# Modulation sums turned by transposes and one reduction, a weight split moved, fewer filler products

## The diff under test

The two small products per sum, each with a matrix `pick` that adds the quadrants, become one transpose of the whole 128x128 part for each of shift and scale; a reduction on VectorE, one for each group, then adds the four columns of each condition. The factor 0.5 that `pick` carried moves into the conditions, which now take two VectorE instructions. The split of the first key weight tile goes from before the first scaling of x to between the two VectorE instructions of the first h. `WARM_ON` goes from 8 to 5.

```diff
--- before.py
+++ after.py
@@ -70,7 +70,7 @@
 B_MOD, QUADS = 4, 4
 B_SUMS, B_FIRST = (0, 1, 2, 3), 3
 B_RSTD = 4
-WARM_UP, WARM_ON = 36, 8
+WARM_UP, WARM_ON = 36, 5
 B_TURN = (1, 2, 3)
 FIRST_K, FIRST_V = (7, 5, 0, 1), (6, 2, 3)
 COL_BANKS, TOK_BANKS = (0, 1, 2, 3), (4, 5, 6, 7)
@@ -155,7 +155,7 @@
     cols = sb("cols_sb", [P, NCOL])
     gate_col = sb("gate_col", [P, KT])
     scale1 = sb("scale1", [P, KT])
-    cond_tanh, pick = sb("cond_tanh", [P, 2 * KT]), sb("pick", [P, 2])
+    cond_tanh, mod_sums = sb("cond_tanh", [P, 2 * KT]), sb("mod_sums", [P, 2, 2, 2])
     gq = sb("gq_scaled", [P, 1])
     a_col, b_col = (sb(n, [P, 2, KT]) for n in ("a_col", "b_col"))
     minus_half, ones = sb("minus_half", [P, 16]), sb("ones", [P, 2])
...
@@ -292,11 +292,6 @@
 
     def group_of(j):
         return next(i for i, group in enumerate(GROUPED) if j in group)
-
-    def mod_places(j):
-
-        at = 4 * GROUPED[group_of(j)].index(j)
-        return banks[:, B_MOD, at:at + 2], banks[:, B_MOD, at + 2:at + 4]
 
     late_loads = ({t: NIN + HALF + k for k, t in enumerate(LATE_LOADS)}
                   | {t: NIN + KT + k for k, t in enumerate(LAST_LOADS)})
@@ -676,15 +671,10 @@
 
             def turn_mods(i):
 
-                if i == 0:
-                    pe.wait_ge(pick_made, 1)
                 pe.wait_ge(mods_taken, i + 1)
-                places = sorted(j % 3 for j in GROUPED[i])
-                for j in GROUPED[i]:
-                    for s in range(2):
-                        at = (2 * places.index(j % 3) + s) * P
-                        last = nc.tensor.matmul(mod_places(j)[s], mod_part[i % 2][:, at:at + P], pick[:],
-                                                start=True, stop=True)
+                for s in range(2 * len(GROUPED[i])):
+                    at = slice(s * P, (s + 1) * P)
+                    last = nc.tensor.transpose(banks[:, B_MOD, at], mod_part[i % 2][:, at], ident[:])
                 last.then_inc(mods_turned, 1)
 
             sum_mods(0)
@@ -1311,8 +1301,16 @@
 
             def make_cols(j):
 
-                dve.wait_ge(mods_turned, group_of(j) + 1)
-                shift, scale = mod_places(j)
+                i = group_of(j)
+                if j == GROUPED[i][0]:
+                    dve.wait_ge(mods_turned, i + 1)
+                    n = len(GROUPED[i])
+                    parts = banks[:, B_MOD, 0:2 * P * n].rearrange("p (s q c) -> p s c q", q=QUADS, c=P // QUADS)
+                    nc.vector.tensor_reduce(mod_sums[:, 0:n].rearrange("p n s c -> p (n s) c"), parts[:, :, 0:2, :],
+                                            AX.X, ALU.add).then_inc(mods_added, 1)
+                    dve.wait_ge(mods_added, i + 1)
+                place = sorted(other % 3 for other in GROUPED[i]).index(j % 3)
+                shift, scale = mod_sums[:, place, 0], mod_sums[:, place, 1]
                 nc.vector.tensor_scalar(b_col[:, :, j], shift, cols[:, C_SHIFT + j:C_SHIFT + j + 1], None, ALU.add)
                 nc.vector.tensor_scalar(a_col[:, :, j], scale, scale1[:, j:j + 1],
                                         cols[:, C_NORM + j:C_NORM + j + 1], ALU.add, ALU.mult).then_inc(cols_made, 1)
@@ -1338,6 +1336,8 @@
                 dve.wait_ge(cols_made, j + 1)
                 nc.vector.tensor_scalar(hf[j % 2][:], x_T[:, j], a_col[:, 0, j:j + 1], b_col[:, 0, j:j + 1],
                                         ALU.mult, ALU.add).then_inc(h_made, 1)
+                if j == 0:
+                    split_w(0)
                 dve.wait_ge(h_made, j + 1)
                 dve.wait_ge(h_rounded, j + 1)
                 nc.vector.tensor_tensor(act_lo[:, j, 0:FIRST * P], hf[j % 2][:], act_hi[:, j, 0:FIRST * P].bitcast(F32),
@@ -1349,14 +1349,10 @@
             dve.wait_ge(cond_tanhed, 1)
             dve.wait_ge(cond_cleared, 1)
             halves = lambda ap: ap.rearrange("p (c k) -> p c k", c=2)
-            nc.vector.scalar_tensor_tensor(out=cond_st[:, :, 0:2].rearrange("p k c -> p c k"), in0=halves(cond_tanh[:]),
-                                           scalar=1.0, in1=halves(cols[:, C_COND:C_COND + 2 * KT]), op0=ALU.add,
-                                           op1=ALU.mult).then_inc(cond_made, 1)
-            dve.wait_ge(ident_ready, 1)
-            nc.vector.tensor_reduce(pick[:], ident[:].rearrange("p (q c) -> p c q", q=QUADS)[:, 0:2, :], AX.X, ALU.add
-                                    ).then_inc(picked, 1)
-            dve.wait_ge(picked, 1)
-            nc.vector.tensor_scalar(pick[:], pick[:], 0.5, None, ALU.mult).then_inc(pick_made, 1)
+            nc.vector.tensor_scalar(cond_tanh[:], cond_tanh[:], 1.0, 0.5, ALU.add, ALU.mult).then_inc(cond_halved, 1)
+            dve.wait_ge(cond_halved, 1)
+            nc.vector.tensor_tensor(cond_st[:, :, 0:2].rearrange("p k c -> p c k"), halves(cond_tanh[:]),
+                                    halves(cols[:, C_COND:C_COND + 2 * KT]), ALU.mult).then_inc(cond_made, 1)
             dve.wait_ge(cols_in, 16)
             nc.vector.tensor_scalar(scale1[:], cols[:, C_SCALE:C_SCALE + KT], 1.0, None, ALU.add)
             nc.vector.tensor_scalar(gq[:], cols[:, C_GQ:C_GQ + 1], -DH ** -0.5, None, ALU.mult
@@ -1367,7 +1363,6 @@
             dve.wait_ge(first_summed, 1)
             nc.vector.tensor_scalar(x_meansq[:, 0:FIRST], banks[:, B_SUMS[0]:B_SUMS[-1] + 1, 0], 1.0 / D, EPS, ALU.mult, ALU.add
                                     ).then_inc(first_meaned, 1)
-            split_w(0)
             dve.wait_ge(consts_ready, 1)
             scale_x(0)
             for j in range(KT):
```

More of the change, by code:

```diff
@@ L230, in build_program @@
     ident_cleared, ident_ready, half_ready = sem("ident_cleared"), sem("ident_ready"), sem("half_ready")
[L231 to L234, removed]
+    consts_ready, cond_tanhed, cond_halved, cond_cleared, cond_made = (
+        sem(n) for n in ("consts_ready", "cond_tanhed", "cond_halved", "cond_cleared", "cond_made"))
+    mods_summed, mods_taken, mods_turned, mods_added, cols_made = (
+        sem(n) for n in ("mods_summed", "mods_taken", "mods_turned", "mods_added", "cols_made"))
     w_hi, w_split, w_split_pool, w_used = sem("w_hi"), sem("w_split"), sem("w_split_pool"), sem("w_used")
```

## The computation

```python
def ada_params(cond, w_ada, b_ada):
    mod = jax.nn.silu(cond) @ w_ada + b_ada
    shift, scale, gate = jnp.split(mod, 3, axis=-1)
    return shift[..., None, :], scale[..., None, :], gate[..., None, :]
...
shift, scale, gate = ada_params(c, w_ada[layer], b_ada[layer])
cshift, cscale, cgate = ada_params(c_ctx, w_ada[layer], b_ada[layer])
h = rms_norm(x, norm_g[layer]) * (1.0 + scale) + shift
hc = rms_norm(ctx, norm_g[layer]) * (1.0 + cscale) + cshift
z = h @ w_in[layer]
```

## The kernel as it stood

| | |
|---|---|
| measured time, two runs | 371.04 us median (370.4 and 371.68) |
| profiled execution | 370.86 us; span of the slowest core 369.1 us |
| spans of the cores | 366.6 to 369.1 us |
| TensorE busy | 356.4 us, 97% of the span |
| VectorE, ScalarE, GpSimd busy | 205.3, 168.6, 99.1 us |
| TensorE's share of the chain that ended last | 75% |
| all waits of TensorE for a result in the first 110 us | 2.0 us (start), 2.8 us (squares), 0.8 us (first low part of h) |

### Profiler output for the unedited kernel

One profiled execution on the slowest core, in us unless ns is written; L12 is line 12 of the kernel. 1 busy time (PEld: TensorE's weight loads), 2 busy tenths in 40 slices (PEclk: granted clock), 3 DMA queues, 4 the chain that ended last, 5 costly groups with the idle time before them and its releaser, 6 DMA issues.

```text
span 369.1 us, 6430 instructions; the slowest of 8 cores (366.6 to 369.1 us)
## 1 busy us (share of the span) xinstructions
PE 356.4 (97%) x2420; PEld 293.7 (80%) x2420; DVE 205.3 (56%) x454; ACT 168.6 (46%) x359; POOL 99.1 (27%) x95
## 2 busy tenths in 40 slices
PE   7699999999999999999999999999999989999996
PEld 7576678888888888888888888887787878788884
DVE  1465466575765635589524495535577788422422
ACT  3343236643545524536432833435587988511200
POOL 2100000423220111043532270004648799200000
PEclk9899999999999999999999999999999999999999
DMA  7998985159889075972719606434367786603022
GB/s 202 308 342 280 251 226 162 60 175 195 182 183 218 0 152 171 295 228 39 250 65 264 216 3 186 139 115 126 79 193 217 209 238 205 227 3 114 30 112 87
DMA packets 40543, 62.26 MB, mean 169 GB/s; under 512 B 17584, under 2 KB 22192, under 8 KB 39488
## 3 DMA queue, kind: packets, MB, share of 16 engines
q1 hardware_dynamic: 40512, 61.85, 57.7%
HBM read 57.29 MB, written 6.85 MB: 174 GB/s over the span
## 4 chain that ended last, share of the span: by engine, by line
PE 75%; issue 10%; POOL 8%; DMA 2%; DVE 2%; ACT 1%; SPq 0%; POOLq 0%; DVEq 0%; ACTq 0%
PE banks L320 21%; PE banks L322 21%; PE banks L321 21%; POOL bias L574 6%; DMA x_T<-x_first 2%; PE banks L673 2%; PE banks L883 2%; PE banks L718 2%; PE banks L633 2%; POOL w_a L557 1%; PE banks L860 1%; PE banks L823 1%; PE banks L846 1%; DVE squares_T L1324 1%; PE banks L686 1%
## 5 line engine op out<-in xcount | busy, mean ns | idle before, releaser
L320 PE MATMUL banks<-act_hi,w_a 128*128 128x512 f32 x160 | 63.5, 397 | 0.0
L322 PE MATMUL banks<-act_hi,w_a 128*128 128x512 f32 x160 | 62.3, 390 | 0.0
L321 PE MATMUL banks<-act_lo,w_a 128*128 128x512 f32 x160 | 62.3, 390 | 0.0
L1240 DVE TENSOR_TENSOR w_a<-w_raw,w_a 128x512 fp32r<-128x512 f32 x52 | 34.9, 701 | 40.1 <-ACT w_a L972 40.1
L972 ACT ACTIVATE w_a<-w_raw 128x512 fp32r<-128x512 f32 x64 | 38.5, 628 | 40.5 <-DMA w_raw<-weights 27.5
L320 PE MATMUL banks<-w_a,act_hi 128*128 128x512 f32 x96 | 38.5, 401 | 0.8 <-DVE act_lo L1343 0.8
L574 POOL TENSOR_TENSOR bias<-mask,bias 128x440 f32<-128x440 f32 x32 | 35.9, 1137 | 9.0 <-DMA bias<-bias_tables 9.0
L538 POOL TENSOR_TENSOR h_rstd<-h_meansq,minus_half 128x8 f32<-128x8 f32 x14 | 23.9, 1710 | 50.8 <-DVE h_meansq L1282 50.8
L321 PE MATMUL banks<-w_a,act_hi 128*128 128x512 f32 x96 | 37.5, 390 | 0.0
L322 PE MATMUL banks<-w_a,act_lo 128*128 128x512 f32 x96 | 37.4, 390 | 0.0
L320 PEld LDWEIGHTS banks<-act_hi,w_a 128*128 128x128 f32 x160 | 30.0, 188 | 6.7 <-issue 0.2
(11 more groups left out here) (136 smaller groups left out, 665.6 us busy)
## 6 DMA issues: line engine op xcount, KB each, us to landing
w_raw<-weights SPq DMA_DIRECT2D x72, 256.0 KB, 4.4
mod_blocks<-w_mod SPq DMA_DIRECT2D x8, 1024.0 KB, 9.7
bias<-bias_tables SPq DMA_DIRECT2D x32, 220.0 KB, 4.1
w_gate<-w_gate SPq DMA_DIRECT2D x8, 512.0 KB, 6.8
x_t<-x_rows SPq DMA_DIRECT2D x6, 512.0 KB, 6.7
x_cols<-x_columns SPq DMA_DIRECT2D x6, 512.0 KB, 5.6
v_win<-v_rows SPq DMA_DIRECT2D x12, 240.0 KB, 4.3
v_rows<-v_sb SPq DMA_DIRECT2D x30, 80.0 KB
```

What stands on the lines that cost most here:

```text
L320: nc.tensor.matmul(bank, left[0], right[0], start=first, stop=False)
L321: nc.tensor.matmul(bank, left[0], right[1], start=False, stop=False)
L322: return nc.tensor.matmul(bank, left[1], right[0], start=False, stop=last)
L1240: nc.vector.tensor_tensor(w[:, 1, :], raw[n % RAW][:], w[:, 0, :].bitcast(F32), ALU.subtract).then_inc(w_split, 1)
```

## A guess before measuring

TensorE was taken to bound the kernel where the change acts. Turning 1.15 us and a first product 0.1 us sooner summed to 1.25 us, of which 1.1 us came through: 369.9 us, range 368.7 to 371.4.

## Measured

About level: a run takes 0.38% less time than it did.

| | before | after |
|---|---|---|
| time, median | 371.19 us (40 runs) | 369.78 us (41 runs) |
| ratio to before | | 0.9962, 95% interval 0.9950 to 0.9974 |
| span of the slowest core in the profile | 369.1 us (core 3) | 367.8 us (core 1) |
| VectorE busy | 205.3 us | 206.5 us |
| PE busy | 356.4 us | 355.3 us |

The kernel became 0.4% faster, 1.41 us by the medians. In two of the 41 runs after, of 397 and 416 us, one die had a lower granted clock than the other, and the ratio leaves them out.

A forecast was written before the change was run, and what follows sets the result against it.

The forecast's parts named there:

- TensorE's queue bounds the ramp, so what goes from it comes off the end.: From its first product until well past the ramp, TensorE waits for nothing, so each product removed there shortens the kernel.
- The turning is worth 1.15 us.: Turning of sums: 0.79 to 0.44 us in three groups of two, 1.05 us, plus about 0.1 us in the group of one.
- The first product comes 0.1 us sooner.: Ramp start: moved split frees about 0.5 us; reduction (0.16 us), semaphore round and split return; first product at 21.9 us.
- The reduction lengthens the path to the later h, but no product waits for it.: Later groups: path to h about 0.25 us longer, given back by shorter turning; about half a microsecond to spare.
- The strongest way to slower: the clock falls again after the fillers.: Before the first product: TensorE idle some 1.5 us instead of 0.83, clock falls in ramp, costs about 1.7 us, giving 371.6 us.
- 1.1 of 1.25 us come through, as a stage near the end is paced by GpSimd.: Near the end: GpSimd's mask work paces a stage but starts from TensorE's results; 1.1 us of 1.25 us come through.

## Review

### Why the prediction was right, and which steps were off

The main cause of the outcome is the shorter turning of the modulation sums in TensorE's queue. With the new turning alone, eight fillers and the split in its old place, the kernel took 369.95 us beside 371.36 us (ratio 0.9949, interval 0.9930 to 0.9968). With the split moved and five fillers but the old turning it took 371.03 us beside 371.36 us (0.9991, 0.9971 to 1.0011). The whole change gave 369.78 us beside 371.19 us (0.9962, 0.9950 to 0.9974). The forecast was 369.9 us: a gain of 1.1 us from the 371.04 us of the first two runs, where 1.41 us from 371.19 us were measured. That the two times agree to 0.1 us is partly luck, since a gain that was forecast too small met a starting point that was 0.15 us too low.

The cores reached the spread of the next token tile's root, at 66 to 69 us, 1.89 us sooner in the mean with the whole change, 1.84 us with the new turning alone and 0.05 us with the old turning and the other two parts (one profile each). Of the 1.89 us the three turnings of groups of two in TensorE's queue are 1.33 us. The other 0.56 us were there when the sums of the first group of two began: 0.20 us are the turning of the group of one, in a core that nothing holds up, and the rest, where single executions scatter, transfers are waited for and the clock stayed low for less long with the new turning, was not taken apart.

- *TensorE's queue bounds the ramp, so what goes from it comes off the end.* Right for the part of the queue behind the start of the sums. From the sums of the first group of two to the spread of the next token tile's root, a stretch with three turnings, TensorE took 39.60 us in every core with the old turning and 38.2 to 38.4 us with the new one, with or without the other two parts. These 1.33 us by the profiled cores are most of the 1.41 us by which the medians differ.
- *The turning is worth 1.15 us.* Undersized. Three groups of two gave 1.33 us, 0.44 us each, and the group of one 0.20 us (its stretch between two sums fell from 6.49 to 6.29 us in the profiled cores): 1.53 us. The forecast took the row of the turning alone, 0.79 against 0.44 us. A row of the chain goes from the end of one instruction to the end of the next, so the row of the product behind, 0.34 us after the small products and 0.23 us after the transposes, belongs to the price: 1.13 against 0.67 us. That product is no slower itself. The timelines, before and after, show that the next one starts 0.31 us behind it in both, and that the turning holds the queue, from its start to that product's, for 0.81 us before and 0.36 us after:

```profile
32.76 0.95 PE L686 MATMUL banks<-pick,mod_part 128*128 128x2 f32 x8
33.57 0.48 PE L320 MATMUL banks<-w_a,act_hi 128*128 128x512 f32 x1
33.88 0.39 PE L321 MATMUL banks<-w_a,act_hi 128*128 128x512 f32 x1
...
32.66 0.60 PE L677 MATMUL banks<-ident,mod_part 128*128 128x128 f32 x4
33.02 0.48 PE L315 MATMUL banks<-w_a,act_hi 128*128 128x512 f32 x1
33.33 0.40 PE L316 MATMUL banks<-w_a,act_hi 128*128 128x512 f32 x1
```

  The records of the small products start 0.11 us apart (the first two 0.03 us), and so do those of the transposes: a group of two has eight records before and four after, each with a weight load of its own. The forecast spoke of eight products, where these eight records are four products with two each; the time was that of all of them. The Trainium skill says in "Perfetto Trace Analysis", Transposes, that a logical transpose should be a transpose and no standard matmul; the trace agrees, with 0.44 us for four transposes and 0.79 us for four products of two columns, though those also added the quadrants, which VectorE does now.
- *The first product comes 0.1 us sooner.* Right in size for the VectorE path, and unimportant. From the spread of the roots (the four transposes that put the first reciprocal roots into the bank) to the end of the first low part of h, for which the first product waits, the trace shows 3.19 us in all cores after, and before 3.25 to 3.33 us in six and 3.73 us in two. The old turning with the split moved and five fillers shows 2.97 us in seven cores, so the reduction costs 0.22 us and the moved split gives 0.28 us. What the forecast missed is that in four of the eight cores of the kernel before the path did not end at the first low part: eight fillers, at a clock of 0.50 for part or all of the time, ran on, and the first product came 3.58 to 3.92 us after the spread. With five fillers that was gone, and so it was with eight fillers and the new turning. But with the old turning an earlier first product bought nothing: with the split moved and five fillers it came 1.0 us sooner in the mean, 0.64 us of it behind the spread of the roots, and the sums of the first group of two began at 28.85 us instead of 28.90 us, since the granted clock was 0.50 (1.2 GHz) until 22.0 to 24.2 us in seven cores and the eighth waited 1.48 us for its modulation block. With the new turning it was no different: with it alone the first product came 3.52 to 4.00 us after the spread and with the whole change 3.24 or 3.25 us, but the spread of the next root began at 66.67 and at 66.62 us in the mean.
- *The reduction lengthens the path to the later h, but no product waits for it.* Right: the kernel after shows no wait of TensorE for h after the first one up to 110 us, in any core.
- *The strongest way to slower: the clock falls again after the fillers.* It happened, in two of eight cores of the kernel after. They went to 0.50 at 20.3 to 20.4 us for 3.4 us, after 1.8 and 1.9 us without work before the first product, and needed 47.0 us from the first product to the next root instead of 45.5 us. The price of 1.7 us was near the 1.5 us seen. The idle time was 1.5 us in the forecast, for the slowest core; there it was 0.68 us, because the five fillers ran at 0.50 and took 2.34 us. It did not set the time: these cores had kept the full clock before, began the ramp at 19.5 and 19.8 us, and ended at 365.4 and 366.6 us while the slowest core, which began at 22.13 us, ended at 367.8 us. That fewer fillers make such a fall likelier fits all eight profiles, though nothing tested it alone: of the cores that had the full clock until the first product it fell in 5 of 10 with five fillers and in 2 of 16 with eight.
- *1.1 of 1.25 us come through, as a stage near the end is paced by GpSimd.* Both were undersized, 1.41 us came, and no loss near the end shows. What is gained by 66 us is not given back later: the mean of the cores' spans in the profiles went from 368.1 to 366.1 us, 2.0 us, where 1.89 us had been gained by the next root. Part of that difference is scatter of a single execution, since the cores of one profile end up to 3.7 us apart.

### What to carry to other kernels

When an engine's queue is the bound, price a removed instruction from its start to the start of the one behind it: the row of the chain alone gave 0.35 us for a turning here, the starts 0.45 us, and the stretch with three turnings 0.44 us each. Count records too: a product of two columns and a transpose of 128 took the same 0.11 us per record, and what was saved was half of the records. An earlier start of such a queue is worth only what its next input and its clock allow; look for the next DMA wait and for the granted clock in all cores before counting it. To tell parts of a change of 0.4% apart, find a stretch that only the bounding engine sets: over the cores it was the same to 0.01 us before and within 0.11 us after, while the time needed a dozen runs or more of each kernel.

### What the runs showed of the hardware

- The granted clock of TensorE stayed at 0.50 for 3.4 or 6.8 us and nothing in between, in every core in which it fell ahead of 22 us, over eight profiles with eight cores each. The 38 cores in which it fell ahead of the fillers had been idle for 0.6 to 3.0 us before the sums of squares (2.7 us in core 1 of the kernel after), the other 26 for 1.8 us at most.
- How long it stayed low went with the kind of turning. With small products 12 of 16 early falls lasted 6.8 us, with transposes 1 of 22. It did so at either number of fillers: with eight 3 of 6 against 0 of 10, with five 9 of 10 against 1 of 12. The Trainium skill states in "TensorE: Matmul & The Clock Gate", Part 4, that the full clock does not engage for transposes, as they do not count as busy time in the same way. The traces here point the other way: with the transposes in place of the products the clock came back sooner, and it was 1.00 while the four transposes at 32.66 us ran. Why was not tried, and other products run around the turning in both. The Trainium skill's 275 ns or so for a transpose inside a kernel (bf16, the same section) agree with the 0.27 us that the trace gives each of these fp32 ones; they overlap, start 0.11 us apart, and hold the queue for 0.44 us as four.
- Idle time before the first product did not decide alone whether the clock fell in the ramp. It fell after 1.22 us in two cores with the old turning and five fillers, and did not after 1.86 or 1.87 us in three cores with the new turning and eight. In the kernel after it fell after 1.8 and 1.9 us in two cores, and did not after 1.8 us in a third, whose rows of waits show that a transfer held it up instead:

```profile
PE banks L315 <- DVE act_lo L1343: 1.8, 1, 1.8
PE banks L668 <- DMA mod_blocks<-w_mod: 1.1, 1, 1.1
```
